# A two-layer mixer and mixture-of-experts trunk: three weight splits on VectorE, a split XT, contiguous tokens for the gather, one more buffer for experts

## The chip, the cores and the metric

The kernel runs on one core of a Trainium2 chip. The metric is the device time of one execution in microseconds, from its start to its end; a few runs are given with their median. A profiled execution has a time of its own.

## The reference

256 tokens of width 1024 pass through two layers. Each layer is a mixer and then a mixture of experts (MoE), both with a residual, and a last norm follows. All numbers are float32.

```python
for layer in range(DEPTH):                        # 2
    hn = rmsnorm(h, norm_mix[layer])
    h = h + (mixer_ab if layer == 0 else mixer_cd)(hn, ...)
    h = h + hier_moe(rmsnorm(h, norm_ffn[layer]), ...)
return rmsnorm(h, norm_final)

def hier_moe(xn, ...):                            # 4 groups of 8 experts
    # best group by xn @ w_group, best 2 experts in it by xn @ w_router
    for e in range(32):
        hid = silu(xf @ w_gate[e]) * (xf @ w_up[e])       # 1024 -> 256
        y = y + combine[:, e:e + 1] * (hid @ w_down[e])   # 256 -> 1024
```

`mixer_ab` projects hn to q, k, v, o, gates, gb, gc and x, runs an mLSTM with 4 heads, and beside it a short convolution, yc = gb * conv3(gc * x); both are concatenated and projected back. `mixer_cd` does the same with an S5 state space model and an HGRN2 recurrence. Every expert has three matrices of 1 MB, so the two MoEs read 192 matrices of 1 MB.

## The kernel before

Each engine has its own instruction list, written out by hand, and waits on semaphores. All loads of weights are issued by SyncE's queue (SP) in one fixed order. They go to `ring`, 12 slots of 1 MB, in order of use; the load of a slot waits for `done[s]`, which TensorE raises after its last read of the slot. Since SP's queue is in order, a load that waits holds up all loads behind it. Places outside the ring, named in `spare` (six in layer 0, seven in layer 1), take one matrix each, in memory that is free by then: numbers m = 0 to 95 count the matrices of a layer. In `spare` of layer 0 stand m = 8, 9, 10, 14, 16 and 17, in that of layer 1 m = 6, 8, 9, 10, 14, 16 and 18. `high` is the top of `arena`, `XTf` is XT, which is free once the routing logits are done. `free_spare` holds what each of these loads waits for.

**Mixer of layer 0.** XT is the transposed, normed input. 14 weight units (1024 x 256) are multiplied with it. Unit 0 is plain float32 (`project`); for units 1 to 13 the product is made of three fast products of rounded parts (`project_parts`): ScalarE rounds each half unit (`split_hi`), and GpSimd subtracts (L553, 26 half units) to give the rest, `ring_lo`. `XT_lo`, the rest of XT, lies in the same memory as XT, so VectorE may write it only after unit 0 has been multiplied (L1254, one instruction for all of XT). After unit 11 VectorE computes the convolution (L1305 to L1314), whose last result, rounded and split, is needed for the first output projection (L1524). The four output units are split by VectorE (`split_lo`, L875).

**MoE.** Eight quads of four experts each. For a quad, `gather` (L1569) multiplies the token matrix XN (stationary, 128 x 128 blocks) with one-hot matrices S (moving), 16 products that the profile shows as 32 instructions; VectorE scales the result into XG (`gathered`, L1171); `gate_or_up` (L1585) runs 4 gate and 4 up matrices against it; the hidden values (L1179) are transposed; `down` (L1617); `combine` (L1630). In TensorE's order: gather(0), then for each quad i: gate(i), up(i), gather(i+1), transposes, down(i), combine(i). XN has its 1024 columns numbered 8q + c (q the partition of XT, c the chunk), and the gather takes chunk c of it, so the weights of one product lie 8 floats apart:

```python
xc = XN[:, :, :].rearrange("p b (q c) -> p b c q", c=KC)
```

Before gather(0) come the norm (`norm_columns`, then `norm_rows`, which writes XN, L825), the routing logits on TensorE (L1545) and a chain of short VectorE instructions (`route`). `further_lists` and `further_blocks` are chains of short VectorE instructions as well, which work out blocks of tokens beyond an expert's 32 places; they stand in quad 0, the lists ahead of `hidden`, the blocks behind `transposed`. No further block arises with these inputs. In the last quad the four down matrices are loaded in halves.

GpSimd also zeroes A, a matrix of the mixer of layer 1 (L565), after the last write of H in the MoE of layer 0 (`h_ready` 4). `fin` is the weight of the final norm, 512 KB, loaded from ScalarE's queue.

## Time and profile before

| | us |
|---|---|
| three runs | 778.38, 773.63, 776.69 |
| median | 776.69 |
| the profiled execution | 778.33 |
| its span, on which all rows below are | 776.6 |
| TensorE matmuls busy | 686.7 |
| VectorE, ScalarE, GpSimd busy | 288.7, 160.4, 100.7 |
| data moved by DMA | 240.95 MB, mean 310 GB/s |

TensorE counts as busy while a matmul is in flight, and matmuls overlap, so the busy share says little; how far starts lie apart says more. Layer 0's mixer ends at about 145 us, its MoE at about 378; layer 1's mixer ends at about 537, its MoE at about 768.

### The profile page before, as it was taken

The numbers are of one execution on the slowest core, as the hardware profiler recorded it, in microseconds if no ns is written. First come the engines' busy times: TensorE is split into PE (matmuls) and PEld (weight loads), VectorE is DVE, ScalarE is ACT, GpSimd is POOL, SyncE is SP. The second block draws the span as 40 slices with busy tenths as digits, with TensorE's granted clock in tenths as the row PEclk, the third lists the DMA queues.
The fourth block names the chain that finished last, engine by engine and source line by source line (L and its number), as shares of the span: only waits on it lengthen the run. The fifth ranks groups of instructions, "written<-read, shape, count | busy, mean of one in ns | idle before, by whom it ended". The sixth has DMA issues, their size and how long they took to land.

```text
span 776.6 us, 13401 instructions
## 1 busy us (share of the span) xinstructions
PE 686.7 (88%) x5905; PEld 515.6 (66%) x5905; DVE 288.7 (37%) x694; ACT 160.4 (21%) x224; POOL 100.7 (13%) x68
## 2 busy tenths in 40 slices
PE   8899978999998698799699999779999987879885
PEld 6899967885666266465488877658766654636652
DVE  3401397534331516710419684464441101101103
ACT  4445334402200000003211122642000000000002
POOL 4586630000000000320000224100000000000000
PEclk9999998999999899989899999889999999889999
DMA  9999546739899999999994233246588999999993
GB/s 281 288 284 314 197 146 250 292 135 401 346 423 421 420 420 420 421 420 400 353 368 148 83 121 151 110 157 251 220 376 317 423 422 420 422 421 421 421 405 122
DMA packets 71383, 240.95 MB, mean 310 GB/s; under 512 B 15612, under 2 KB 40216, under 8 KB 47768
## 3 DMA queue, kind: packets, MB, share of 16 engines
q1 hardware_dynamic: 70168, 237.92, 79.1%
q10 hardware_dynamic: 1152, 2.11, 0.8%
q8 instruction: 50, 0.82, 0.4%
q14 instruction: 13, 0.11, 0.0%
HBM read 238.96 MB, written 1.05 MB: 309 GB/s over the span
## 4 chain that ended last, share of the span: by engine, by line
PE 51%; DMA 26%; DVE 11%; SPq 4%; ACT 2%; issue 2%; POOL 2%; POOLq 0%; DVEq 0%
DMA ring<-in_moe_w_up_dram 23%; PE pair L1585 11%; PE pair L1569 8%; PE pair L1729 8%; PE pair L1496 6%; PE pair L1524 4%; PE pair L1617 3%; DMA ring<-in_moe_w_down_dram 3%; SPq L458 2%; PE pair L1630 1%; SPq L455 1%; PE pair L1807 1%; SPq L453 1%; PE pair L1892 1%; PE bank L1630 1%
## 5 line engine op out<-in xcount | busy, mean ns | idle before, releaser
L1585 PE MATMUL pair<-ring,arena 128*32 128x256 f32 x1936 | 129.3, 414 | 31.8 <-DMA ring<-in_moe_w_up_dram 31.6
L1585 PEld LDWEIGHTS pair<-ring,arena 128*32 128x32 f32 x1936 | 72.4, 119 | 86.4 <-issue 55.1
L1569 PEld LDWEIGHTS pair<-arena,XN 128*128 128x128 f32 x512 | 122.9, 334 | 7.1 <-issue 5.9
L1569 PE MATMUL pair<-arena,XN 128*128 128x128 f32 x512 | 126.0, 406 | 1.0 <-DVE arena L1153 0.9
L1179 DVE TENSOR_TENSOR arena<-arena,pair 128x256 f32<-128x256 f32 x16 | 6.7, 421 | 188.2 <-PE pair L1585 188.2
L1617 PE MATMUL pair<-ring,arena 128*32 128x512 f32 x464 | 58.6, 595 | 11.5 <-DVE arena L1171 8.6
L553 POOL TENSOR_TENSOR ring_lo<-ring,hi_parts 128x1024 fp32r<-128x1024 f32 x26 | 62.2, 2401 | 41.9 <-ACT hi_parts L676 41.5
L624 ACT ACTIVATE arena<-pair 128x512 f32<-128x512 f32 x16 | 9.6, 598 | 268.5 <-PE pair L1617 268.5
L1729 PE MATMUL pair<-hi_parts 128*128 128x256 f32 x208 | 60.8, 292 | 4.2 <-DVE XT_lo L1254 2.1
L1171 DVE TENSOR_TENSOR arena<-pair,NW 128x512 f32<-128x512 f32 x32 | 22.1, 692 | 102.8 <-PE pair L1569 102.8
L676 ACT ACTIVATE hi_parts<-ring 128x1024 fp32r<-128x1024 f32 x42 | 43.6, 1052 | 37.5 <-PE pair L1729 22.1
L1496 PE MATMUL pair<-XT,ring 128*128 128x256 f32 x192 | 45.2, 393 | 0.0
L1729 PEld LDWEIGHTS pair<-hi_parts 128*128 128x128 f32 x208 | 41.3, 199 | 5.0 <-DVE arena L1305 2.3
L1729 PE MATMUL pair<-XT_lo,hi_parts 128*128 128x256 f32 x144 | 42.2, 293 | 0.0
L1729 PE MATMUL pair<-hi_parts,ring_lo 128*128 128x256 f32 x144 | 42.1, 292 | 0.0
L1617 PEld LDWEIGHTS pair<-ring,arena 128*32 128x32 f32 x464 | 16.9, 109 | 37.9 <-issue 26.6
L1496 PEld LDWEIGHTS pair<-XT,ring 128*128 128x128 f32 x192 | 37.0, 196 | 6.4 <-issue 0.8
L1630 PE MATMUL pair<-arena 128*128 128x512 f32 x64 | 34.4, 618 | 0.0
L1524 PE MATMUL pair<-hi_parts,mix_parts 128*128 128x512 f32 x80 | 28.8, 426 | 5.7 <-DVE ring_lo L875 5.7
L1630 PE MATMUL bank<-arena 128*128 128x512 f32 x64 | 32.7, 592 | 0.0
L556 POOL TENSOR_TENSOR COS<-iota,s 128x2048 f32<-128x2048 f32 x1 | 3.6, 3610 | 214.3 <-DVE chmask L1140 214.3
L1499 PE MATMUL pair<-ring,XT 128*128 128x256 f32 x128 | 29.6, 384 | 0.0
(427 smaller groups left out, 967.9 us busy)
## 6 DMA issues: line engine op xcount, KB each, us to landing
ring<-in_moe_w_gate_dram SPq DMA_DIRECT2D x62, 1024.0 KB, 15.8
ring<-in_moe_w_up_dram SPq DMA_DIRECT2D x59, 1024.0 KB, 17.7
ring<-in_moe_w_down_dram SPq DMA_DIRECT2D x50, 1024.0 KB, 14.7
ring<-in_ab_w_in_dram SPq DMA_DIRECT2D x14, 1024.0 KB, 11.1
ring<-in_cd_w_in_dram SPq DMA_DIRECT2D x10, 1024.0 KB, 12.4
ring<-in_moe_w_down_dram SPq DMA_DIRECT2D x16, 512.0 KB, 12.7
ring<-in_ab_w_out_dram SPq DMA_DIRECT2D x4, 1024.0 KB, 9.7
arena<-in_moe_w_down_dram SPq DMA_DIRECT2D x4, 1024.0 KB, 5.0
```

What stands on the lines that cost most here:

```text
L458: sp.dma_start(columns(to, 1), columns(src(2, (NQ - 1) * QE + r), 1)).then_inc(landed, 16)
L553: pool.tensor_tensor(w_lo, w, w_hi.bitcast(F32), ALU.subtract).then_inc(lo_ready, 1)
L676: sc.activation(w_hi, w, ACT.Copy).then_inc(hi_ready, 1)
L1171: v.tensor_tensor(XG[:, 4 * g:4 * g + 4, :], bank[g][:, :].rearrange("p (c t) -> p c t", t=P), NW[:, 2 * layer + 1, 4 * g:4 * g + 4].unsqu ...
L1496: ins = mm(ps[g], w[:, c, g * P:(g + 1) * P], XT[:, c, :], start=c == 0, stop=c == KC - 1)
L1499: ins = mm(ps[g], XT[:, c, g * P:(g + 1) * P], w[:, c, :], start=c == 0, stop=c == KC - 1)
L1524: ins = mm(bank[first + 2 * bb + n][:, :], m, w[:, cut_n], start=start and k == 0 and j == 0, stop=stop and k == 1 and j == 2)
L1569: ins = mm(bank[c // 4][:, (c % 4) * P:(c % 4 + 1) * P], xc[:, b, c, :], S[:, b], start=b == 0, stop=b == NB - 1)
L1585: ins = mm((up_ps if k else gate_ps)[cols_of[r], :], XG[:, c, cols_of[r]], w[:, c, :], start=c == 0, stop=c == KC - 1)
L1617: ins = mm(bank[n][cols_of[r], :], HT[:, c, cols_of[r]], w[:, c, n * 512:(n + 1) * 512], start=c == 0, stop=c == 1)
L1630: ins = mm(bank[4 + 2 * b + n][:, :], Q[:, b], Y[:, n * 512:(n + 1) * 512], start=start, stop=stop)
L1729: ins = mm(ps[g], wt, xs, start=cx == 0 and m == 0, stop=cx == KC - 1 and m == 2)
```

## The change

1. **Three splits on VectorE.** GpSimd makes 23 of the 26 splits of layer 0's input weights. The last three (q = 23, 24, 25: `LATE` and on) are VectorE's, one before the convolution and two between its steps.
2. **XT split in halves.** Unit 0 runs chunk by chunk, raises `xt_half` after four of eight chunks, and VectorE writes XT_lo in two instructions. Unit 1 starts with the first half; the second is waited for at q = 1.
3. **Contiguous tokens.** `norm_rows` of norms 1 and 3 reads H at a stride of 8 floats and writes XN in chunk order, and the gather reads 128 neighbouring floats.
4. **A third upper place.** Y of the MoE lies over the temporaries of the routing, which frees room for a third matrix in `high`. It takes m = 17 in both layers; XT takes m = 18 in both (layer 0: m = 17 before). Since Y overwrites the temporaries, `further_blocks` now stands directly behind `further_lists`, ahead of `hidden` of quad 0.
5. **fin in ET**, which is an expert's place in quad 0 of layer 1: its load is issued after quad 1 of layer 1 instead of after the logits.
6. **A is zeroed early**, without the wait for `h_ready` 4, right behind the phase arithmetic in the MoE of layer 0.
7. The scratch of a square in norm 3 is moved.

On VectorE, at the convolution of layer 0 (`arena<-pair,arena` is gc * x; the rows with PT are the taps, the last of each step multiplies with gb; `ring_lo<-ring,hi_parts` is a split), before:

```order
L1305 TENSOR_TENSOR arena<-pair,arena 128x2x256 x2
L1309 TENSOR_SCALAR arena<-arena,PT 128x256
L1311 SCALAR_TENSOR_TENSOR arena<-arena,PT 128x256 x2
L1314 TENSOR_TENSOR arena<-arena 128x256
L1309 TENSOR_SCALAR arena<-arena,PT 128x256
L1311 SCALAR_TENSOR_TENSOR arena<-arena,PT 128x256 x2
L1314 TENSOR_TENSOR arena<-arena 128x256
L1309 TENSOR_SCALAR arena<-arena,PT 128x256
L1311 SCALAR_TENSOR_TENSOR arena<-arena,PT 128x256 x2
L1314 TENSOR_TENSOR arena<-arena 128x256
L1309 TENSOR_SCALAR arena<-arena,PT 128x256
```

and now:

```order
L1315 TENSOR_TENSOR arena<-pair,arena 128x2x256 x2
L880 TENSOR_TENSOR ring_lo<-ring,hi_parts 128x1024
L1322 TENSOR_SCALAR arena<-arena,PT 128x256
L1324 SCALAR_TENSOR_TENSOR arena<-arena,PT 128x256 x2
L1327 TENSOR_TENSOR arena<-arena 128x256
L880 TENSOR_TENSOR ring_lo<-ring,hi_parts 128x1024
L1322 TENSOR_SCALAR arena<-arena,PT 128x256
L1324 SCALAR_TENSOR_TENSOR arena<-arena,PT 128x256 x2
L1327 TENSOR_TENSOR arena<-arena 128x256
L880 TENSOR_TENSOR ring_lo<-ring,hi_parts 128x1024
L1322 TENSOR_SCALAR arena<-arena,PT 128x256
L1324 SCALAR_TENSOR_TENSOR arena<-arena,PT 128x256 x2
```

The three splits stand before the first, second and third step of the convolution; behind them the rows go on as before.

On VectorE, in quad 0 of an MoE (`arena<-arena,pair` 128x256 is `hidden`, `pair,NW` is `gathered` of quad 1, the two COPY rows are `transposed`), before:

```order
L971 TENSOR_SCALAR arena<-arena 128x64
L972 SCALAR_TENSOR_TENSOR arena<-arena 128x64
L1179 TENSOR_TENSOR arena<-arena,pair 128x256
L1171 TENSOR_TENSOR arena<-pair,NW 128x512 x2
L1184 COPY arena<-pair 128x256
L1186 COPY arena<-pair 128x256
L977 TENSOR_TENSOR arena<-arena 128x64
L978 TENSOR_REDUCE arena<-arena 128x2
L980 SCALAR_TENSOR_TENSOR arena<-iota,arena 128x16 x2
```

and now (the end of `further_lists`, the first row of `further_blocks`, its last two, then quad 0 goes on):

```order
L976 TENSOR_SCALAR arena<-arena 128x64
L977 SCALAR_TENSOR_TENSOR arena<-arena 128x64
L982 TENSOR_TENSOR arena<-arena 128x64
...
L1000 TENSOR_SCALAR xid<-arena 128x16
L1001 CAST xid<-arena 128x1
L1184 TENSOR_TENSOR arena<-arena,pair 128x256
L1176 TENSOR_TENSOR arena<-pair,NW 128x512 x2
L1189 COPY arena<-pair 128x256
```

All 22 rows of `further_blocks` have moved ahead of `hidden`; before, its first row stood behind the second COPY.

On SP, the loads of layer 0's first quads (m = 11 is the first row), before:

```order
L455 DMA ring<-in_moe_w_down_dram 128x2048
L455 DMA ring<-in_moe_w_gate_dram 128x2048 x2
L455 DMA SIN<-in_moe_w_gate_dram 128x2048
L455 DMA ring<-in_moe_w_gate_dram 128x2048
L455 DMA COS<-in_moe_w_up_dram 128x2048
L455 DMA XT<-in_moe_w_up_dram 128x2048
L455 DMA ring<-in_moe_w_up_dram 128x2048 x2
```

and now:

```order
L457 DMA ring<-in_moe_w_down_dram 128x2048
L457 DMA ring<-in_moe_w_gate_dram 128x2048 x2
L457 DMA SIN<-in_moe_w_gate_dram 128x2048
L457 DMA ring<-in_moe_w_gate_dram 128x2048
L457 DMA COS<-in_moe_w_up_dram 128x2048
L457 DMA arena<-in_moe_w_up_dram 128x2048
L457 DMA XT<-in_moe_w_up_dram 128x2048
L457 DMA ring<-in_moe_w_up_dram 128x2048
L457 DMA ring<-in_moe_w_down_dram 128x2048 x4
```

m = 17 now goes to `arena` and m = 18 to XT; one up matrix fewer is loaded to the ring ahead of the down matrices of quad 1. In layer 1 m = 17 goes from the ring to `arena` in the same way.

The diff, cut to its core:

```diff
-        Y = cut(D)
...
         Q = cut(NB, P)
+        Y = arena[:, cut.at:cut.at + D]
...
-        high = [arena[:, room - (2 - j) * UNIT:room - (1 - j) * UNIT] for j in range(2)]
-        fin = cut(D)
+        high = [arena[:, room - (3 - j) * UNIT:room - (2 - j) * UNIT] for j in range(3)]
+        fin = ETf[:, 0:D]
...
-        spare = [{8: GTf, 9: high[0], 10: high[1], 14: SINf, 16: COSf, 17: XTf},
-                 {6: ETf, 8: GTf, 9: high[1], 10: high[0], 14: SINf, 16: COSf, 18: XTf}]
+        spare = [{8: GTf, 9: high[1], 10: high[2], 14: SINf, 16: COSf, 17: high[0], 18: XTf},
+                 {6: ETf, 8: GTf, 9: high[2], 10: high[1], 14: SINf, 16: COSf, 17: high[0], 18: XTf}]
...
+        LATE = OUT0 - 3
...
-                elif home is SINf or home is COSf:
+                elif home is SINf or home is COSf or home is high[0]:
...
-            for q in range(OUT0):
+            for q in range(LATE):
...
-            pool.wait_ge(h_ready, 4)
             pool.memset(A[:, :, :, :], 0.0).then_inc(a_zero, 1)
...
+                    if layer == 1 and i == 1:
+                        act.dma_start(fin, norm_final.rearrange("(o n) -> o n", o=1).to_broadcast([P, D]))\
+                            .then_inc(late_in, 16)
...
-            act.wait_ge(logit_psum, 2)
-            act.dma_start(fin, norm_final.rearrange("(o n) -> o n", o=1).to_broadcast([P, D]))\
-                .then_inc(late_in, 16)
...
+                    if k in (1, 3):
+                        v.tensor_scalar(XN[:, b, :].rearrange("p (c q) -> p c q", c=KC),
+                                        H[:, b, :].rearrange("p (q c) -> p c q", c=KC), rinv[:, j:j + 1], None, ALU.mult)\
+                            .then_inc(xn_ready, 1)
+                        continue
...
                         further_lists(layer)
+                        further_blocks(layer)
...
                     transposed(main, n0 + i)
-                    if i == 0:
-                        further_blocks(layer)
...
-            dve.wait_ge(done[plan0[0][2]], plan0[0][3])
-            v.tensor_tensor(XT_lo[:, :, :], XT[:, :, :], XT_hi.bitcast(F32), ALU.subtract).then_inc(xt_split, 1)
+            for h in range(2):
+                if h == 0:
+                    dve.wait_ge(xt_half, 1)
+                else:
+                    dve.wait_ge(done[plan0[0][2]], plan0[0][3])
+                half = slice(h * KC // 2, (h + 1) * KC // 2)
+                v.tensor_tensor(XT_lo[:, half, :], XT[:, half, :], XT_hi[:, half, :].bitcast(F32), ALU.subtract)\
+                    .then_inc(xt_split, 1)
...
+            split_lo(LATE)
             dve.wait_ge(x_used, 2)
             for j in range(NH):
+                if 0 < j < OUT0 - LATE:
+                    split_lo(LATE + j)
...
-                xc = XN[:, :, :].rearrange("p b (q c) -> p b c q", c=KC)
+                xc = XN[:, :, :].rearrange("p b (c q) -> p b c q", c=KC)
```

## Rows read from the trace of the kernel before

**Rows 1.** The page: GB/s in 40 equal slices of the span.

```profile
GB/s 281 288 284 314 197 146 250 292 135 401 346 423 421 420 420 420 421 420 400 353 368 148 83 121 151 110 157 251 220 376 317 423 422 420 422 421 421 421 405 122
```

**Rows 2.** The chain that ended last, parts of both MoEs: start, us, what.

```profile
156.31 7.89 PE pair L1569 x32
...
180.20 3.64 PE pair L1617 x32
...
187.47 7.04 PE pair L1585 x128
...
246.21 24.11 DMA ring<-in_moe_w_up_dram
...
547.39 7.87 PE pair L1569 x32
```

**Rows 3.** Windows: busy times, then granted clock, DMA share, GB/s.

```profile
156.00:164.00 8.00, 7.69 (x32) 7.70 (x32) 2.18 (x10) 0.00 (x0) 0.00 (x0) 0.79 0.02 5
156.00:172.00 16.00, 15.69 (x164) 12.59 (x164) 6.50 (x26) 0.38 (x1) 0.00 (x0) 0.89 0.21 74
188.00:212.00 24.00, 23.29 (x224) 15.09 (x216) 6.54 (x26) 4.66 (x9) 0.00 (x0) 1.00 0.87 344
548.00:564.00 16.00, 16.00 (x166) 12.89 (x166) 5.68 (x20) 0.38 (x1) 0.00 (x0) 1.00 0.49 183
580.00:604.00 24.00, 23.29 (x224) 15.15 (x220) 3.36 (x9) 1.58 (x3) 0.00 (x0) 1.00 0.76 298
```

**Rows 4.** The chain, two stretches with contiguous 128-wide weights.

```profile
147.16 3.51 PE pair L1545 x32
...
386.17 7.60 PE pair L1863 x64
```

**Rows 5.** Timeline near 22 us, VectorE.

```profile
18.42 3.62 DVE L1250 COPY prow<-logdt 16x64 f32<-16x64 f32 x2 [0.95 <-DMA prow<-in_hgrn_lb_dram]
...
22.23 2.29 DVE L1254 TENSOR_TENSOR XT_lo<-XT,hi_parts 128x2048 fp32r<-128x2048 f32 x1 [0.19 <-PE pair L1496]
```

**Rows 6.** Timeline, VectorE, end of layer 0's mixer.

```profile
104.38 5.05 DVE L1311 SCALAR_TENSOR_TENSOR arena<-arena,PT 128x256 f32<-128x256 f32 x2
...
109.81 0.35 DVE L1309 TENSOR_SCALAR arena<-arena,PT 128x256 f32<-128x256 f32 x1
...
111.58 0.35 DVE L1309 TENSOR_SCALAR arena<-arena,PT 128x256 f32<-128x256 f32 x1
...
117.45 2.46 DVE L875 TENSOR_TENSOR ring_lo<-ring,hi_parts 128x1024 fp32r<-128x1024 f32 x2
```

**Rows 7.** Timeline, GpSimd, same stretch.

```profile
101.79 7.37 POOL L553 TENSOR_TENSOR ring_lo<-ring,hi_parts 128x1024 fp32r<-128x1024 f32 x3 [7.49 <-ACT hi_parts L676]
```

**Rows 8.** Window: the first output projection of layer 0.

```profile
116.00:124.00 8.00, 5.18 (x12) 4.13 (x13) 7.58 (x9) 3.60 (x5) 0.00 (x0) 0.58 0.78 327
```

**Rows 9.** Timeline, VectorE, norm, routing and first quad of layer 0.

```profile
148.44 0.75 DVE L825 TENSOR_SCALAR XN<-H,rinv 128x1024 f32<-128x1024 f32 x1
...
150.76 0.67 DVE L905 SCALAR_TENSOR_TENSOR arena<-pair,rinv,rb 128x4 f32<-128x4 f32 x4 [0.68 <-PE pair L1545]
...
152.35 0.27 DVE L922 TENSOR_TENSOR arena<-arena 128x64 f32<-128x64 f32 x1
...
154.25 0.23 DVE L938 TENSOR_TENSOR arena<-arena 128x64 f32<-128x64 f32 x1
...
171.48 0.42 DVE L1179 TENSOR_TENSOR arena<-arena,pair 128x256 f32<-128x256 f32 x1 [3.05 <-PE pair L1585]
...
180.35 0.22 DVE L977 TENSOR_TENSOR arena<-arena 128x64 f32<-128x64 f32 x1
...
186.56 0.15 DVE L996 CAST xid<-arena 128x1 int32<-128x1 f32 x1
```

**Rows 10.** Timeline near 380 us: GpSimd and VectorE.

```profile
379.52 1.38 POOL L565 MEMSET arena<- 128x1536 f32 x1 [43.83 <-DVE H L1213]
...
380.00 1.44 DVE L825 TENSOR_SCALAR XN<-H,rinv 128x1024 f32<-128x1024 f32 x1
```

More of the change, by code:

```diff
@@ L234, in hybrid_trunk @@
         exf = cut(XB)
-        high = [arena[:, room - (2 - j) * UNIT:room - (1 - j) * UNIT] for j in range(2)]
-        fin = cut(D)
-        assert cut.at <= room - 2 * UNIT
+        high = [arena[:, room - (3 - j) * UNIT:room - (2 - j) * UNIT] for j in range(3)]
+        fin = ETf[:, 0:D]
+        assert cut.at <= room - 3 * UNIT
         XTf = XT[:, :, :].rearrange("p c t -> p (c t)")
-        spare = [{8: GTf, 9: high[0], 10: high[1], 14: SINf, 16: COSf, 17: XTf},
-                 {6: ETf, 8: GTf, 9: high[1], 10: high[0], 14: SINf, 16: COSf, 18: XTf}]
+        spare = [{8: GTf, 9: high[1], 10: high[2], 14: SINf, 16: COSf, 17: high[0], 18: XTf},
+                 {6: ETf, 8: GTf, 9: high[2], 10: high[1], 14: SINf, 16: COSf, 17: high[0], 18: XTf}]
         squares = [t.rearrange("p a b -> p (a b)") for t in (XT[:, :, :], XN[:, :, :])]
-        squares = [squares[0], squares[1], squares[0], arena[:, 4 * NH * T:6 * NH * T], squares[1]]
+        squares = [[t[:, b * D:(b + 1) * D] for b in range(NB)] for t in squares]
+        squares = [squares[0], squares[1], squares[0], [arena[:, 0:D], arena[:, 3 * NH * T:4 * NH * T]], squares[1]]
         pairs = [ctx.enter_context(nc.psum_tensor(f"pair{i}", [P, 2, 512], F32)) for i in range(3)]
@@ L338, in hybrid_trunk @@
         hi_ready, lo_ready, half_used = sem("hi_ready"), sem("lo_ready"), sem("half_used")
-        xt_split, x_used = sem("xt_split"), sem("x_used")
+        xt_split, x_used, xt_half = sem("xt_split"), sem("x_used"), sem("xt_half")
         out_lo_ready = sem("out_lo_ready")
@@ L425, in free_spare @@
                     sp.wait_ge(conv_ready, NH)
-                    if home is high[1]:
+                    if home is high[2]:
                         sp.wait_ge(hT_psum, NB)
@@ L429, in free_spare @@
                     sp.wait_ge(y_psum, NH)
-                elif home is high[1]:
+                elif home is high[2]:
                     sp.wait_ge(o_psum, NB)
@@ L597, in norm @@
                         act.wait_ge(h_ready, 2 * (k - 1) + b + 1)
-                    junk = squares[k][:, b * D:(b + 1) * D]
-                    a.then(sc.activation(junk, H[:, b, :], ACT.Square, accum_out=stat[:, j:j + 1]))
+                    a.then(sc.activation(squares[k][b], H[:, b, :], ACT.Square, accum_out=stat[:, j:j + 1]))
                     sc.activation(rms[:, j:j + 1], stat[:, j:j + 1], ACT.Sqrt, bias=cst[:, 0:1], scale=1.0 / D)\
@@ L1514, in out_parts @@
                         if b == 0:
-                            pe.wait_ge(out_lo_ready, q + k + 1 - OUT0)
+                            pe.wait_ge(out_lo_ready, q + k + 1 - LATE)
                         _, w_lo, w_hi = parts_of(q + k)
@@ L1718, in project_parts @@
                     q = 2 * (n - 1) + h
-                    pe.wait_ge(lo_ready, q + 1)
+                    if q == 1:
+                        pe.wait_ge(xt_split, 3)
+                    if q < LATE:
+                        pe.wait_ge(lo_ready, q + 1)
+                    else:
+                        pe.wait_ge(out_lo_ready, q + 1 - LATE)
                     w_hi = W_hi[:, q % HI].rearrange("p (c n) -> p c n", n=UC)
@@ L1739, in _ @@
                 if n == 0:
-                    project(ps, s, use, True)
+                    w = unit(s, use).rearrange("p (c n) -> p c n", c=KC)
+                    for c in range(KC):
+                        for g in range(2):
+                            ins = mm(ps[g], w[:, c, g * P:(g + 1) * P], XT[:, c, :], start=c == 0, stop=c == KC - 1)
+                        if c == KC // 2 - 1:
+                            ins.then_inc(xt_half, 1)
+                    ins.then_inc(done[s], 1)
                 else:
```

## The prediction

> **What bounds the kernel now.** I read the row of GB/s by slices first [rows 1]. Two long plateaus near 420 GB/s are the MoEs: there the loads set the pace, and the chain of waits runs through loads of 24 us [rows 2]. Between the plateaus the rate sinks as low as 83 GB/s. So a plateau ends when its bytes are through, and what shortens a layer is only what starts the plateau earlier or fills a gap of the queues ahead of it. The windows give these gaps [rows 3]: a DMA share of 0.21 over 156 to 172 us is 12.6 us idle, 0.87 over 188 to 212 is 3.1 us, in layer 1 0.49 of 16 us is 8.2 us and 0.76 of 24 us is 5.8 us. Together 15.7 us in layer 0 and 14.0 us in layer 1. In each gap SP waits for TensorE to give back ring slots, and in that stretch the chain is TensorE's alone [rows 2]: gather 7.9 us, gate and up 7.04, down 3.64, and 3.6 from the end of down(0) at 183.84 to the next gates at 187.47. Ahead of gather(0) every microsecond on the chain of the mixer or of the routing shifts all that follows.
>
> **The gather.** 32 instructions take 7.89 us at a granted clock of 0.79 and 7.87 us at 1.00 [rows 2, 3]. That is 246 ns each whatever the clock, so something else than the array limits it. Two stretches with contiguous stationary blocks of 128 x 128 float32 stand beside it: 32 in 3.51 us with 36 moving columns and 64 in 7.60 us with 128, part of them at the lower clock [rows 4]. That is 3.5 to 3.8 us for 32; I take 3.6. The transfer is direct, since shape, type and moving operand stay.
>
> A contiguous gather can feel the clock, which the strided one did not. In layer 0 the clock is 0.79 over 156 to 164, so 1.7 us of those 8 are lost (1.00 stands for 2.4 GHz, 0.50 for 1.2 GHz) [rows 3]; I charge them to the stretch. Layer 1 has 1.00 there.
>
> *Layer 0, on the old times.* Load m = 17 (now in the arena) and 18 (XT) no longer need a ring slot, so one more load of 1.05 MB, 2.5 us at 421 GB/s, fills the gap: the queues are busy until 158.6 instead of 156.1. Gate(0) ends at 156.3 + 3.6 + 3.5 + 1.7 = 165.1 (before at 167.7, and data flowed 1.0 us later, as the 12.6 us demand). The gap is 158.6 to 166.1, or 7.5 us. Then 13 loads wait in line until 198.6. Down(1), whose slots the next load needs, ends at 197.0: up(0) 168.6, gather(1) 172.2, down(0) from 174.4 (next part) to 178.0, combine 181.6, gate and up(1) 188.7, gather(2) 192.3, down(1) 193.4 to 197.0. With 1 us of latency it is just in time, and the second gap is gone. Gain 15.7 - 7.5 = **8.2 us**.
>
> *Layer 1.* The queues were busy until 551.6. One more load adds 2.5, and the 512 KB of fin, which were sent there, leave (1.2), so 552.9. Gate(0) ends at 547.4 + 3.6 + 3.5 = 554.5, data from 555.5: gap 2.6. Eight loads last until 575.4; gate(1) is done at 574.6 and is 0.2 late with the latency. Down(1) ends at 586.4, twelve loads at 585.6: gap 1.8. fin goes into this gap or behind it; its bytes are counted. Gain 14.0 - 4.6 = **9.4 us**. Beyond these gaps loads are ahead of TensorE, and a faster gather buys nothing: 12 of the 16 lie there or at the edge.
>
> **further_blocks ahead of hidden.** It lasts from 180.35 to 186.7, 6.4 us, and the lists end 4.2 us behind gather(0) (171.48 less 3.05 idle) [rows 9]. So hidden(0) can begin 10.6 us behind gather(0), while up(0) needs 7.0: the old gather(1) of 7.8 us would have covered it, the new one of 3.6 just covers it, but then hidden (0.4), gathered (1.4) and the copy (0.4) follow one another, and down(0) starts 1.2 us later than it could. That is in the times above. Only quad 0 pays.
>
> **norm_rows.** One of these took 0.75 us; VectorE was ready 0.68 us before the logits [rows 9]. Now H is read at a stride of 8 floats. Bounds: 0.75 us, if nothing changes, which is the only case without loss; and 1.23 us (a 128x1024 split with two operands, [rows 6]) times the gather's own 2.2, or 2.7 us. A row between them reads at that very stride: the product over 8 experts x 4 groups, 64 elements in 0.27 us, where 64 contiguous ones take 0.23 [rows 9]. From 1.23 us for 1024 and 0.23 for 64 an instruction has 0.16 us of fixed time, so the strided element takes 1.7 ns, and 1024 of them 1.9 us. I take this, as it is the one row with the stride. Per layer 2 x (1.9 - 0.75) - 0.7 = **1.6 us lost**, twice.
>
> **Convolution and splits.** GpSimd's three splits ran from 101.79 to 109.16 [rows 7], and in this time single steps of the convolution took 2.5 us which alone take 0.35 to 0.5 [rows 6]: the same tap pair is 5.05 us beside GpSimd; one whole step without it is 1.77 (109.81 to 111.58). The convolution ended at 111.58 + 3.5 = 115.1. Now three splits of 1.2 us and four steps of 1.77 end at 101.8 + 3.6 + 7.1 = 112.5: **2.6 us** gained, up to the first output projection. ScalarE's rounding for q = 23 and 24 comes in time; q = 25 follows a half unit of TensorE, and VectorE takes it at about 107.7. TensorE needs the three at about 104, 107 and 110, when they are there. If VectorE were late by a split, 1.2 us of this go.
>
> TensorE, which stands still until that projection, does so for 2.6 us less. Behind the pause the clock over 116 to 124 was 0.58, and TensorE was busy for 5.18 of these 8 us [rows 8]; at 1.2 GHz half of them, 2.6 us, are lost. A shorter pause may keep the clock: bounds 0 and 2.6, I take **1.3 us**.
>
> **XT in halves.** VectorE is busy until 22.04 with small copies, and XT_lo then takes 2.29 us [rows 5], for which TensorE waits. Half of it is enough now: **1.2 us**. What could eat it is a split of GpSimd that isn't ready, which would leave 0; the other end is the whole 2.3, if the copies came first.
>
> **A early.** The zeroing at 379.52 overlaps a norm row that takes 1.44 us instead of 0.75 [rows 10]: **0.7 us**. At its new place it lies on the plateau. The moved scratch costs nothing: ScalarE's squares keep their size.
>
> **Sum.** 1.2 + 2.6 + 1.3 + 8.2 - 1.6 + 0.7 + 9.4 - 1.6 = 20.2 us. The profiled execution took 778.33 (span 776.6), 1.6 above the median, so it becomes 758.1 and the median 776.69 becomes **756.5 us**.
>
> **A rule against it.** The Trainium skill ("Advanced Engine Details and Errata", Memory Cachelines) states that SBUF is read in lines of 16 bytes and that full speed needs two hits in a line; by it the gather's stride of 32 bytes is slow, as rows 2 show, but VectorE's new reading of H would be as slow, and by that the time is that of rival 1.
>
> **Rivals.** (1) *The stride only changes hands at full price.* Norm rows of 2.7 us: each layer loses 3.2 instead of 1.6, so 759.7. For it the ratio in the gather, against it the 0.27 us row. 17%. (2) *The stride isn't what slows the gather.* It stays at 7.8. Then the extra load only moves the gap: down(1) still ends at 207.1, the line of loads only runs dry 2.5 us sooner. Left are 1.2 + 2.6 + 1.3 + 0.7 - 3.2 = 2.6 us: 774.1. Against it stand rows 4. 8%. (3) *The clock stays up* in both stretches of layer 0 that I charged for it, the output projection (1.3 more) and gather(0) (1.7 more): 753.5. The routing's pauses ahead of gather(0) stay as they are, so only 10%. (4) *Slower than before:* the strided norm rows stand bare on the chain, four of them. At 7.0 us each they eat the other 23.4 us (4 x (7.0 - 0.75) - 1.4, up to rounding), at 8.9 the kernel is 1% slower. That is 6.7 ns an element, four times what the 0.27 us row gives. 2%. The forecast itself 60%; another 3% for several small misses that end between 763 and 769.
>
> **Range.** The low end takes rival 3 (3.0 less), norm rows without loss (3.2) and the spread of the runs, 2 us: 748. The high end is rival 1 without the clock's gain (1.3) and with that spread: 763. About 1% is what a measurement here can tell from no change, so faster, below 769, holds the forecast, rivals 1 and 3 and the small misses: 0.90; same 0.08; slower 0.02.
>
> **What would show it.** Right: 32 gather instructions in 3.5 to 3.8 us; a DMA gap of about 7 us ahead of layer 0's plateau and none at down(1); no convolution step above 0.5 us; norm rows near 1.9 us. Wrong: gathers above 5 us; a gap at down(1) of 3 us or more; TensorE waiting for a split of VectorE near 104 to 110 us; the rate on the plateaus below 420 GB/s, which no term allows for.

## The result and the profile after

Before 776.67 us (median of 4, 773.63 to 778.38), after **747.78 us** (median of 4, 746.01 to 748.77): ratio 0.963, 95% interval 0.9594 to 0.9665, faster. The gain is 28.9 us where I had summed 20.2, and the time lies just below my range. The profiled execution took 747.36 us, its span is 745.6.

The page of the kernel after has this row of GB/s by 40 slices; against [rows 1] the even part of the first plateau begins in slice 10 instead of 12, with 18.6 us to a slice, and the slice of 346 ahead of it is gone:

```profile
GB/s 277 314 268 292 269 144 308 304 225 423 421 421 421 420 421 421 420 421 392 351 370 172 79 124 139 118 165 258 324 411 375 423 422 421 421 420 421 421 403 107
```

The chain that ended last, in the kernel after, at the two first gathers (start, us, what):

```profile
149.56 3.85 PE pair L1582 x32
...
166.12 3.64 PE pair L1630 x32
...
173.39 7.04 PE pair L1598 x128
...
525.85 3.85 PE pair L1582 x32
```

The gather fell from 7.89 and 7.87 us to 3.85 [rows 2]. The DMA gaps, by windows of the kernel after (us; busy time and count of each engine; granted clock, DMA share, GB/s):

```profile
148.00:164.00 16.00, 15.52 (x203) 12.31 (x201) 12.07 (x50) 0.38 (x1) 0.00 (x0) 1.00 0.54 195
164.00:212.00 48.00, 45.40 (x457) 24.83 (x457) 17.48 (x71) 10.22 (x17) 0.00 (x0) 1.00 1.01 421
528.00:540.00 12.00, 12.00 (x173) 8.89 (x172) 9.87 (x39) 0.38 (x1) 0.00 (x0) 1.00 0.70 268
560.00:572.00 12.00, 11.29 (x109) 5.22 (x111) 2.25 (x7) 1.19 (x2) 0.00 (x0) 1.00 0.91 347
```

Layer 0: 0.46 of 16 us is 7.4 us, and nothing is idle from 164 to 212, so the gap at down(1) is gone. Layer 1: 3.6 and 1.1 us. [Rows 3] had 15.7 and 14.0. The clock behind the first gather is 1.00 here, not 0.79. The same stretch of the kernel after, profiled a second time (c_after, where gather(0) starts at 147.04 us):

```profile
144.00:160.00 16.00, 15.15 (x197) 11.74 (x197) 11.81 (x55) 1.87 (x3) 0.00 (x0) 1.00 0.61 225
```

Here the gap is 0.39 of 16 us, or 6.2 us. The first profile has a stretch at the lower clock at 144 us, in the routing, and its gather(0) starts 0.9 us later behind the mixer than c_after's, while the queues run dry as late behind it in both.

VectorE at the start and in the convolution (start, length, engine and line, operation, what it waited for):

```profile
18.64 1.11 DVE L1254 COPY prow<-logdt 16x64 f32<-16x64 f32 x2 [1.26 <-DMA prow<-in_hgrn_lb_dram]
19.68 1.21 DVE L1263 TENSOR_TENSOR XT_lo<-XT,hi_parts 128x1024 fp32r<-128x1024 f32 x1
22.15 2.05 DVE L1263 TENSOR_TENSOR XT_lo<-XT,hi_parts 128x1024 fp32r<-128x1024 f32 x1 [1.27 <-PE pair L1761]
...
103.45 1.22 DVE L880 TENSOR_TENSOR ring_lo<-ring,hi_parts 128x1024 fp32r<-128x1024 f32 x1
104.59 0.35 DVE L1322 TENSOR_SCALAR arena<-arena,PT 128x256 f32<-128x256 f32 x1
104.97 1.00 DVE L1324 SCALAR_TENSOR_TENSOR arena<-arena,PT 128x256 f32<-128x256 f32 x2
106.01 0.42 DVE L1327 TENSOR_TENSOR arena<-arena 128x256 f32<-128x256 f32 x1
...
140.56 1.16 DVE L825 TENSOR_SCALAR XN<-H,rinv 128x1024 f32<-128x1024 f32 x1
...
141.83 1.15 DVE L825 TENSOR_SCALAR XN<-H,rinv 128x1024 f32<-128x1024 f32 x1
```

The pair of taps that took 5.05 us takes 1.00 [rows 6]. The strided norm rows take 1.16 us, not the 1.9 that I had put down.

**By stages.** I cut every profile at the same four rows: the start of the last residual row of the first mixer, of the first one of layer 0's experts, of the third one of the second mixer, and of the first one of layer 1's experts. These are the rows of the kernel after (last two numbers: first and last start):

```profile
L899 DVE TENSOR_TENSOR H<-H,pair x4: 680/683/690, 134.0 to 137.4; 128x512 f32<-128x512 f32 x4
...
L1217 DVE TENSOR_TENSOR H<-H,pair x2: 679/684/689, 360.2 to 360.8; 128x512 f32<-128x512 f32 x2
...
L899 DVE TENSOR_TENSOR H<-H,bank x2: 679/684/689, 514.1 to 514.7; 128x512 f32<-128x512 f32 x2
...
L1217 DVE TENSOR_TENSOR H<-H,pair x2: 682/684/687, 736.8 to 737.4; 128x512 f32<-128x512 f32 x2
```

| profile of | mixer 0 | experts 0 | mixer 1 | experts 1 |
|---|---|---|---|---|
| before | 145.3 | 231.7 | 158.7 | 232.1 |
| before, again (c_before) | 143.5 | 232.0 | 158.2 | 232.2 |
| b_xthalves | 140.8 | 232.8 | 154.6 | 232.2 |
| b_contig | 145.5 | 224.6 | 156.1 | 221.7 |
| a_strided | 134.5 | 231.6 | 156.5 | 233.9 |
| a_poolsplits | 141.3 | 222.0 | 158.4 | 222.7 |
| a_wholext | 141.5 | 222.4 | 157.7 | 222.8 |
| a_zerolate | 135.8 | 222.4 | 156.9 | 222.8 |
| a_twoplaces | 137.4 | 225.0 | 156.0 | 222.5 |
| a_twoplaces_early | 135.9 | 225.4 | 155.8 | 223.6 |
| a_warm | 134.3 | 222.0 | 164.7 | 222.9 |
| a_warm_one | 135.8 | 221.0 | 157.1 | 222.6 |
| a_swap | 134.8 | 223.5 | 156.3 | 222.9 |
| a_swap_warm | 134.5 | 222.0 | 156.2 | 222.9 |
| after | 137.4 | 222.8 | 153.9 | 222.7 |
| after, again (c_after, c_after2) | 135.8, 137.4 | 222.0, 223.7 | 156.1, 156.6 | 222.8, 222.6 |

Names with b_ start from the kernel before, with a_ from the one after; each is described below. None of them changes what is computed.

### The profile page after: what moved, and what is told of

Same layout as the page of the kernel before. It is cut to its first block, busy times and chain, and to the rows that moved or that the text cites. A ratio compares the mean times of both kernels' runs of the same rounds, so it can differ in the third digit from the quotient of the medians.

```text
span 745.6 us, 13401 instructions
## 1 busy us (share of the span) xinstructions
PE 628.9 (84%) x5905; PEld 455.8 (61%) x5905; DVE 292.7 (39%) x698; ACT 160.2 (21%) x224; POOL 95.3 (13%) x65
## 4 chain that ended last, share of the span: by engine, by line
PE 46%; DMA 28%; DVE 14%; SPq 5%; ACT 3%; issue 2%; POOL 2%; POOLq 0%; DVEq 0%
DMA ring<-in_moe_w_up_dram 25%; PE pair L1598 10%; PE pair L1747 8%; PE pair L1509 5%; PE pair L1537 4%; PE pair L1630 3%; PE pair L1582 3%; DMA ring<-in_moe_w_down_dram 3%; SPq L455 2%; SPq L460 2%; PE pair L1643 2%; DVE ring_lo L880 1%; SPq L457 1%; PE pair L1831 1%; PE bank L1643 1%
## 5 line engine op out<-in xcount | busy, mean ns | idle before, releaser
L1598 PE MATMUL pair<-ring,arena 128*32 128x256 f32 x1904 | 138.8, 438 | 62.2 <-DMA ring<-in_moe_w_up_dram 44.6
L1598 PEld LDWEIGHTS pair<-ring,arena 128*32 128x32 f32 x1904 | 78.1, 125 | 120.9 <-issue 95.0
L1582 PEld LDWEIGHTS pair<-arena,XN 128*128 128x128 f32 x512 | 58.4, 192 | 6.9 <-issue 5.8
L1582 PE MATMUL pair<-arena,XN 128*128 128x128 f32 x512 | 61.4, 278 | 0.9 <-DVE arena L1158 0.9
L555 POOL TENSOR_TENSOR ring_lo<-ring,hi_parts 128x1024 fp32r<-128x1024 f32 x23 | 57.0, 2488 | 28.2 <-ACT hi_parts L679 27.9
L1630 PEld LDWEIGHTS pair<-ring,arena 128*32 128x32 f32 x464 | 17.0, 109 | 37.4 <-issue 26.2
L1509 PE MATMUL pair<-XT,ring 128*128 128x256 f32 x160 | 36.3, 383 | 0.0
L622 ACT ACTIVATE arena<-pair 128x256 f32<-128x256 f32 x16 | 6.1, 383 | 127.1 <-PE pair L1598 127.1
L1509 PEld LDWEIGHTS pair<-XT,ring 128*128 128x128 f32 x160 | 29.9, 190 | 4.7 <-issue 0.4
```

The source lines that it names most:

```text
L555: pool.tensor_tensor(w_lo, w, w_hi.bitcast(F32), ALU.subtract).then_inc(lo_ready, 1)
L1509: ins = mm(ps[g], w[:, c, g * P:(g + 1) * P], XT[:, c, :], start=c == 0, stop=c == KC - 1)
L1582: ins = mm(bank[c // 4][:, (c % 4) * P:(c % 4 + 1) * P], xc[:, b, c, :], S[:, b], start=b == 0, stop=b == NB - 1)
L1598: ins = mm((up_ps if k else gate_ps)[cols_of[r], :], XG[:, c, cols_of[r]], w[:, c, :], start=c == 0, stop=c == KC - 1)
L1630: ins = mm(bank[n][cols_of[r], :], HT[:, c, cols_of[r]], w[:, c, n * 512:(n + 1) * 512], start=c == 0, stop=c == 1)
```

## The experiments

Medians are of 4 or 5 runs each (c_before: 10); the kernel before, on the same chips, took 776.3 to 778.1.

**Both kernels again.** No edit.

> The kernel before, unchanged, run a second time with a profile of its own. The two profiles at hand end 31.0 us apart, of which I can lay 20.2 us to the steps that I summed and about 4.9 us to the second mixer, where nothing was changed. Theory C (the 4.9 us are chance): the low-clock stretches of 25.5, 404.4 and 489.8 to 527 us lie elsewhere in this second profile, and the time from the end of the first layer's residual rows to the end of the second mixer's differs by 2 us or more from the 153.25 us of the first profile (382.49 to 535.74). Theory D (they come from the change, which shifts where the clock falls): the stretches lie within 1 us of where they lay, and that time is 153.2 within 0.5 us.

> The changed kernel, unchanged, run a second time with a profile of its own. Theory C (chance): its low-clock stretches lie elsewhere than at 65.5, 113.2, 144.0, 222.5, 253.2 and 280.5 us, and the second mixer takes 2 us more or less than the 148.4 us of the first profile (365.65 to 514.05). Theory D (they belong to the program): same places within 1 us and 148.4 within 0.5 us. In both the time stays within 746 to 749 us.

776.76 and 748.04 us (ratio 0.9653, interval 0.9608 to 0.9698). Some stretches at the lower clock are gone: c_before has none at 25 us, c_after none at 65 and at 144 us, where the first profile of the change lost 1.0 us in the routing. Most of the others stay where they were, but for a shift of at most 5 us. Counted as in these expectations, the second mixer of the changed kernel took 150.6 us, 2.2 more than in its first profile, that of the kernel before 152.7, 0.6 less. So theory C holds for the changed kernel's time; for the kernel before its bound of 2 us was missed, and the time is near theory D's. What differs is how long the clock stays low: in the second mixer 10.2 us in the first profile of the change and 17.0 in c_after, 23.8 in the first profile of before and 20.4 in c_before. The second mixer is the same code in all kernels here (but for the zeroing and a_warm's added matmuls); it took 154.6 to 158.7 us in four profiles of the before kind (mean 156.9) and 153.9 to 158.4 in twelve of the after kind without a_warm (mean 156.5). Its time follows the low clock in both kinds: 153.9 us with 10.2 us of it, 154.6 with 13.6, 155.8 to 156.2 with 17.0 (five profiles), 156.3 to 158.4 with 20.4 (eight), 158.7 with 23.8. The 4.8 us between the two first profiles are therefore mostly the spread of single runs; the plain pairs (158.7 and 158.2 against 153.9, 156.1 and 156.6) would still leave room for 2 or 3 us.

**The gather's stride**, taken back in the kernel after, and alone in the kernel before:

```diff
 a_strided:
-                    if k in (1, 3):
-                        v.tensor_scalar(XN[:, b, :].rearrange("p (c q) -> p c q", c=KC),
-                                        H[:, b, :].rearrange("p (q c) -> p c q", c=KC), rinv[:, j:j + 1], None, ALU.mult)\
-                            .then_inc(xn_ready, 1)
-                        continue
-                xc = XN[:, :, :].rearrange("p b (c q) -> p b c q", c=KC)
+                xc = XN[:, :, :].rearrange("p b (q c) -> p b c q", c=KC)
 b_contig: the same lines the other way, in the kernel before
```

> The changed kernel with the old order of the tokens: the norm rows write contiguous halves again and the gather takes its weights at a stride of eight elements. Theory A (the stride makes the gather slow, and the blocks' DMA gap then opens anew in each layer): gather blocks of 32 matmuls go from 3.8 back to 7.9 us, 4 us in the first and again 4 us later in each layer, less the norm rows' few tenths: 17 to 22 us in all, 765 to 770 us. Rival B (the third place and the early blocks would have closed the gap by themselves): each layer loses only the first gather's 4 us, about 8 us in all, 756 us. Rival C (the stride is not what slows the gather): 748 us.

> The kernel before with nothing but the contiguous tokens: the norm rows write them in pairs and the gather reads 128 neighbouring ones. It has two upper places and late blocks. Theory A (the stride is worth most of the change by itself): gather blocks of 3.8 us, the first gather of each layer 4 us shorter and the third one 4 us shorter again unless the DMA queues set the end there: 761 us if all of it is gained, 769 us if the gap behind the second block stays where the DMA queues left it and only the first 4 us of each layer are won. Rival C (not the stride): 776 to 777 us.

767.09 us (ratio to before 0.9906, interval 0.9872 to 0.994) and 759.06 (0.9801, 0.9761 to 0.9841): 19.1 us lost against c_after and 17.6 gained. Rivals B and C fall; b_contig lies 2 us below its theory A. The costliest groups, of a_strided and of b_contig (busy, mean ns; idle before):

```profile
L1577 PE MATMUL pair<-arena,XN 128*128 128x128 f32 x512 | 126.0, 406 | 1.5 <-DVE arena L1153 1.5
```

```profile
L1574 PE MATMUL pair<-arena,XN 128*128 128x128 f32 x512 | 61.4, 278 | 0.9 <-DVE arena L1158 0.9
```

Windows of a_strided show that the gaps open again, behind the first one more in layer 0 and two more in layer 1:

```profile
144.00:160.00 16.00, 15.53 (x166) 12.70 (x169) 8.50 (x37) 0.67 (x2) 0.00 (x0) 0.89 0.37 141
190.00:200.00 10.00, 9.29 (x55) 4.41 (x58) 5.42 (x24) 4.09 (x8) 0.00 (x0) 1.00 0.52 197
536.00:552.00 16.00, 16.00 (x166) 12.89 (x167) 9.45 (x38) 0.38 (x1) 0.00 (x0) 1.00 0.53 207
564.00:572.00 8.00, 8.00 (x128) 4.41 (x130) 0.00 (x0) 0.38 (x1) 0.00 (x0) 1.00 0.66 236
578.00:588.00 10.00, 9.29 (x53) 5.04 (x53) 2.24 (x7) 1.19 (x2) 0.00 (x0) 1.00 0.45 165
```

0.63 x 16 + 0.48 x 10 = 14.9 us in layer 0 and 7.5 + 2.7 + 5.5 = 15.7 in layer 1, about as wide as before (15.7 and 14.0). With the strided gather the third place and the early blocks gain 0.6 us in the experts of layer 0 and lose 1.7 in layer 1.

**The third upper place and the early blocks.** In a_twoplaces both are taken out, in a_twoplaces_early the place alone (Y then has memory of its own again; the diff is cut):

```diff
-  spare = [{8: GTf, 9: high[1], 10: high[2], ..., 17: high[0], 18: XTf}, ...]
+  spare = [{8: GTf, 9: high[0], 10: high[1], ..., 17: XTf}, ...]
 a_twoplaces also:
-  further_lists(layer); further_blocks(layer)
+  further_lists(layer)
   transposed(main, n0 + i)
+  if i == 0: further_blocks(layer)
```

> The changed kernel without the third upper place and with the further blocks taken up late again, so that beside the contiguous tokens nothing is left of the change in the experts. Theory A (my sum: the DMA queues stand empty behind the two blocks until the gather is done, and what the third place saves is that gap): each layer's experts take about 2 us longer than with it, 222.5 to 224.5 us, 752 us in all. Rival (the contiguous tokens are all that counts in the experts): 748 us within 1. The kernel before with only contiguous tokens took 224.6 us for the first layer's experts and 221.7 for the second's, which speaks for a number between the two.

> The changed kernel without the third upper place, but with the further blocks taken up early, as the change has it. The kernel with neither took 750.7 us, 2.7 more than with both, all of it in the first layer's experts (225.0 against 222.4 us). Theory A (the third place's load of 2.5 us is what those 2.7 us are; early blocks only delay down(0) by 1.2 us, which is off the chain once loads set the pace): 750.7 us within 1. Rival (early blocks are the gain, by bringing what follows gather(1) forward): 748 us.

750.73 us (ratio 0.9673, interval 0.9645 to 0.9701) and 752.50 (0.9686, 0.9657 to 0.9715). The place is worth about one load in layer 0: 225.0 and 225.4 us against 222.4, the mean of ten. In layer 1 it gives nothing that shows beside a_twoplaces (222.5 against 222.6 to 222.9), and b_contig, with late blocks, two places and the last norm's weights loaded early, is shorter still by 1.1 us than the kernel after and by 0.8 than a_twoplaces. The load of these weights (fin) is the step of the change in these experts that the last two don't share (beside the scratch of a square); b_contig issues it behind the logits, where it fills part of the gap: 0.72 of 16 us from 536 us are busy there, 0.62 of 16 us from 528 us in a_twoplaces, 4.5 against 6.1 us idle. So loading fin late may cost layer 1 part of a microsecond; no run changes that load alone. Early blocks alone seem to cost 1.1 us there (223.6 against 222.5), as one profile each says; the medians cannot tell them apart. The third place with late blocks was not tried: it needs the memory that these blocks still read.

**XT's low half**, whole again in the kernel after (a_wholext), and in halves alone in the kernel before (b_xthalves):

```diff
 a_wholext:
-            for h in range(2):
...
-                v.tensor_tensor(XT_lo[:, half, :], XT[:, half, :], XT_hi[:, half, :].bitcast(F32), ALU.subtract)\
-                    .then_inc(xt_split, 1)
+            dve.wait_ge(xt_half, 1)
+            dve.wait_ge(done[plan0[0][2]], plan0[0][3])
+            v.tensor_tensor(XT_lo[:, :, :], XT[:, :, :], XT_hi.bitcast(F32), ALU.subtract).then_inc(xt_split, 1)
```

> The changed kernel with VectorE's low half of the transposed rows made by one instruction again; the order of matmuls stays. Theory A (what TensorE waits for ahead of the first unit's low products is that instruction's end): the second unit starts 1.2 us later, 749.2 us. Theory B (the start of the kernel gained 2.4 us only because VectorE's copies of the permutation rows no longer stood behind GpSimd's splits): the second unit stays within 0.5 us of 22.2 us and the time at 748.

> The kernel before with XT's low half made in two instructions and nothing else. My forecast gave this 1.2 us (775.4). Undoing it in the changed kernel cost 4.1 us, of which the trace shows 2.6 as the second unit's start (24.8 instead of 22.2 us) and about 1.7 as a stretch at the lower clock that follows the pause at 25 us. Theory A (it is worth as much alone): second unit at 22.2 us, 772.5 to 774 us. Rival (it needs the faster copies of the changed kernel): second unit at 23.6 us, 775.4 us.

752.14 us (0.9683, 0.9652 to 0.9714), 4.1 above the kernel after, and 770.83 (0.9917, 0.9889 to 0.9945), 6.0 below the kernel before. The mechanism of theory A holds in both, and I expected too little: mixer 0 is 5.2 us longer in the one (against a mean of 136.3) and 4.0 shorter in the other (against 144.8). VectorE in c_before, then in b_xthalves:

```profile
18.62 1.07 DVE L1250 COPY prow<-logdt 16x64 f32<-16x64 f32 x2 [1.29 <-DMA prow<-in_hgrn_lb_dram]
22.22 2.29 DVE L1254 TENSOR_TENSOR XT_lo<-XT,hi_parts 128x2048 fp32r<-128x2048 f32 x1 [2.53 <-PE pair L1496]
```

```profile
19.52 1.21 DVE L1259 TENSOR_TENSOR XT_lo<-XT,hi_parts 128x1024 fp32r<-128x1024 f32 x1
22.15 1.88 DVE L1259 TENSOR_TENSOR XT_lo<-XT,hi_parts 128x1024 fp32r<-128x1024 f32 x1 [1.43 <-PE pair L1751]
```

In c_before the copies are done at 19.69, and VectorE stands idle for 2.53 us, but XT_lo starts at 22.22 all the same: it waits for unit 0 on TensorE, not for the copies. In halves the first is done at 20.73, beside unit 0, and TensorE's unit 1 starts at 22.2 us without a pause instead of at 24.8. Behind the pause the clock can fall, as windows of a_wholext show; the kernel after has 1.00 in both:

```profile
22.00:26.00 4.00, 1.58 (x9) 1.41 (x8) 2.53 (x2) 3.80 (x5) 0.00 (x0) 0.85 1.10 348
26.00:30.00 4.00, 4.00 (x27) 4.00 (x27) 3.10 (x7) 1.25 (x3) 0.00 (x0) 0.72 1.10 348
```

That is 0.15 x 4 + 0.28 x 4 = 1.7 us of full clock lost. It was so in three of the four profiles with XT_lo in one piece, and in none of the thirteen with halves. The fourth is c_before, with the same pause of 2.4 us, and against it the first mixer of b_xthalves is 2.7 us shorter, about the 2.6 of the start alone.

**All splits on GpSimd**, as before:

```diff
-  LATE = OUT0 - 3
+  LATE = OUT0
-  split_lo(LATE)
```

> The changed kernel with all 26 weight splits on GpSimd again, as before; the rest of the change stays. Theory A (VectorE's convolution and its own splits waited for the port that GpSimd held): the convolution's step of 128x512 takes 2.5 and 5 us again instead of 0.4 and 1.0, and the first out projection starts 2.6 to 3.0 us later: 750.6 to 751.0 us, with the rest of the convolution as the trace of before had it. Rival (the convolution would have ended in time anyway, the out projection waits for its input): 748 us.

753.13 us (0.9699, 0.9671 to 0.9728), 5.1 above. VectorE's taps in it:

```profile
97.72 2.53 DVE L1321 TENSOR_SCALAR arena<-arena,PT 128x256 f32<-128x256 f32 x1
100.28 5.05 DVE L1323 SCALAR_TENSOR_TENSOR arena<-arena,PT 128x256 f32<-128x256 f32 x2
```

The first output projection starts at 114.72 us instead of 111.83, 2.9 us later and so within the 2.6 to 3.0 that were expected; the time I expected, 750.6 to 751.0, left out the clock behind the longer pause, which does the rest. Windows of a_poolsplits, then of a_warm_one (below):

```profile
112.00:116.00 4.00, 1.28 (x3) 1.12 (x4) 3.77 (x4) 3.50 (x5) 0.00 (x0) 0.69 1.01 424
116.00:120.00 4.00, 4.00 (x11) 3.03 (x11) 3.90 (x6) 0.00 (x0) 0.00 (x0) 0.50 0.49 209
```

```profile
112.00:116.00 4.00, 4.00 (x18) 3.23 (x18) 3.90 (x5) 1.66 (x2) 0.00 (x0) 1.00 1.02 426
116.00:120.00 4.00, 4.00 (x24) 3.34 (x23) 3.17 (x4) 1.88 (x4) 0.00 (x0) 1.00 0.68 236
```

A granted clock of 0.50 is 1.2 GHz. All five profiles with TensorE's pause of 5.67 us have such a stretch of 6.8 us behind it, six of the seven with a pause of 2.92 us one of 3.4, and the five with a pause of 1.4 to 1.9 us or a filled one none.

**A zeroed late**, as before:

```diff
+  pool.wait_ge(h_ready, 4)
   pool.memset(A[:, :, :, :], 0.0).then_inc(a_zero, 1)
```

> The changed kernel with A zeroed by GpSimd only after the first layer's residual rows are done, as before. My forecast put 0.7 us on this step: 748.7 us. What the trace of the change shows speaks for nothing: VectorE's second norm row waits for ScalarE's squares now, and those end when they ended before, so 748.0 us. The time of the second mixer (153.9 and 156.1 us in the two profiles of the change, 158.2 and 158.7 before) should lie within 153.5 to 157 us; 158 us or more would say that the early zeroing is what shortened it.

748.43 us (0.9643, 0.962 to 0.9665), 0.4 above 748.04: nothing that can be told, and its second mixer took 156.9 us, inside the expected 153.5 to 157. Why it gains nothing is shown by a_warm, next.

**Pauses filled.** Unread matmuls of 128x128 at three places (a_warm), at one (a_warm_one), the weights' step moved (a_swap), and both (a_swap_warm):

```diff
+  keep_warm(12, bank[4])          # a_warm, a_warm_one; 5 in a_swap_warm
   pe.wait_ge(copied0, 12)
...
+  keep_warm(32, bank[3])          # a_warm
   norm(2)
...
 a_swap, a_swap_warm, VectorE (and ScalarE in the same way):
+  split_lo(OUT0)
   mix_part(1, MT0, MT_hi, MT0_lo, NH, 2 * NH)
-  split_lo(OUT0)
```

> The changed kernel with matmuls that nobody reads put into three pauses of TensorE: 12 ahead of the first output projection, 32 ahead of the second mixer's norm and 16 in its outputs. Nothing of the computation is changed. In the profiles of one kernel the second mixer takes 153.9 us with 10.2 us at the lower clock in it and 156.1 with 17.0, in that of another 158.2 with 20.4. Theory A (pauses bring the lower clock, and it costs a third of its length there): with the pauses filled 2 to 4 us go, 744 to 746 us. Rival (the added matmuls stand in the way of what they wait for, or the clock falls elsewhere): 748 to 750 us.

> The changed kernel with 12 unread matmuls of 128x128 (2.84 us) in TensorE's pause of 2.92 us ahead of the first output projection, and nothing more. Theory A (the shorter pause still costs a stretch at the lower clock behind it, 3.4 us long in the one profile of the change and in the other): the projection no longer has it, the first mixer ends 1.5 us earlier and the time is 746.5 us. Rival (the time comes back in other pauses): 748 us.

> The changed kernel with one step moved: ScalarE rounds the first output weights before the mixed rows instead of behind them, and VectorE takes their low half in the 1.12 us in which it now waits for ScalarE. TensorE waits at 110.3 to 111.8 us for this low half, which stood last. Theory A: the first output projection starts 1.1 us earlier, 746.9 us, and 745.5 us if the shorter pause keeps the clock too. Rival (the next low half is then what is late, or ScalarE's rounding waits for its slot): 748 us.

> The same with five unread matmuls (1.2 us) in what is left of the pause. Theory A: 1.1 us from the order and 1.5 us from the clock, 745.4 us. Rival (they don't add up, since a pause of 1.8 us keeps the clock by itself): as the kernel with the order alone.

> The changed kernel once more, as the base for the three others on this chip: 748 us within 1. Its second mixer, counted from the end of the first layer's experts, took 153.9 and 156.1 us in the two profiles so far; a third value inside 153.5 to 157 us says that the spread of one kernel is as wide as what I had seen between the kernel before and after.

a_warm 752.36 us (0.9682), slower than the kernel after by 4.3, and my fault: the 32 matmuls take 10.0 us. TensorE and VectorE in it, at the end of layer 0:

```profile
361.81 10.02 PE L1484 MATMUL pair<-ones 128*128 128x128 f32 x64 [4.65 <-issue]
```

```profile
359.37 0.75 DVE L830 TENSOR_SCALAR XN<-H,rinv 128x1024 f32<-128x1024 f32 x1
```

No row of another engine holds them back, and yet they start 4.65 us behind the experts' last matmul. The kernels before and after, at the same place, show the same pause, and their profiles put it down to VectorE's norm row (4.82 us in a_zerolate):

```profile
382.49 3.68 PE L1483 MATMUL pair<-ident,XN 128*128 128x128 f32 x16 [4.69 <-DVE XN L825]
```

```profile
365.65 3.32 PE L1496 MATMUL pair<-ident,XN 128*128 128x128 f32 x16 [4.67 <-DVE XN L830]
```

But the first norm row, the one that TensorE needs there, was done at 360.12 in a_warm, 1.7 us before TensorE ran on. Between the two lie a register load (the number of further blocks) and the branches that leave the experts' code. So something in TensorE's own instruction stream holds this place, and a norm row that is 0.7 us faster gains nothing there. Sixteen of the seventeen profiles show this pause at 4.58 to 4.82 us. The other one is c_after2:

```profile
364.16 0.75 DVE L830 TENSOR_SCALAR XN<-H,rinv 128x1024 f32<-128x1024 f32 x1
...
365.31 3.57 PE L1496 MATMUL pair<-ident,XN 128*128 128x128 f32 x16 [3.36 <-DVE XN L830]
```

Here TensorE ran on after 3.36 us, 0.40 behind the end of the first norm row (364.91), so in such an execution the row itself may set the start. Why the pause was shorter this once is open.

The other four, on one chip: a_warm_one 746.88, a_swap 747.18, a_swap_warm 747.56, c_after2 747.03 us, with ratios 0.9603 to 0.9616, each known to 0.0023 either way. None can be told from the kernel after. In the profiles the steps did what they should (with the moved step the projection starts at 110.84 us, behind 1.91 us of pause; in the three kernels mixer 0 takes 134.5 to 135.8 us against 136.3), but the 1 to 2 us are within what the other stages vary by. The changed kernel stays the best that I can show.

## Why the prediction was right and where it was wrong

The direction, what the gather's stride costs and what the gaps of the DMA queues are worth held. The sum was too small, and in two steps (XT in halves, A early) I had the wrong wait. The means of the stages over the profiles that have the same code in them, against my terms:

| stage | before | after | gain | forecast |
|---|---|---|---|---|
| mixer 0 | 144.8 | 136.3 | 8.5 | 5.1 |
| experts 0 | 232.2 | 222.4 | 9.8 | 6.6 |
| mixer 1 | 156.9 | 156.5 | 0.4 | 0.7 |
| experts 1 | 232.2 | 222.8 | 9.4 | 7.8 |
| sum | | | 28.1 | 20.2 |

Of the 7.9 us between the sums, 3.4 are the first mixer's (2.8 of it XT in halves), 3.0 the norm rows of both layers, and 1.7 fit the clock that I charged to layer 0's experts; the second mixer gave 0.3 less than forecast.

*XT in halves: 1.2 forecast, about 4 measured.* This step failed: the wait in it was wrong. I took VectorE to be what held the first half back, from one row of 3.62 us that was long in that execution [rows 5]; c_before shows it at 1.07 us with XT_lo no earlier. What I named "the other end", the whole 2.3 us, was the likely case and missing from my range, and the clock behind this pause (1.7 us where it fell) I did not cost at all. The norm rows and the clock behind gather(0), further down, missed by as much, but their better ends stood in the range; this one did not.

*Convolution and splits: 2.6 forecast, 2.9 measured; the clock behind it 1.3 forecast.* Together they were 3.9, and mixer 0 bears out 4.5 (8.5 less 4.0); undone, 5.0 in the profile and 5.1 in the median. Right in mechanism, a little small.

*Gather and gaps: right in mechanism, with luck in the numbers.* 3.85 us for 3.6; gaps of 7.4 and 4.7 us for 7.5 and 4.6; none at down(1). But my 7.5 contained 1.7 us of clock behind gather(0) that did not come; without it I would have had 5.8, and c_after shows 6.2. The 7.4 of the first profile goes for the most part with the low clock in its routing, which I had not foreseen. In layer 1 the parts were 2.6, 0.2 and 1.8 in the forecast and 3.6 and 1.1 in the profile. Rival 2 is dead. The third place gave its load of 2.5 us in layer 0 only. In layer 1 the gaps' total held, but not by that part: b_contig without the place has the shortest experts of all.

*Clock behind gather(0): 1.7 us charged, 0 found* in any profile with the contiguous gather. This part of rival 3 came true; the other, at the output projection, did not, since six of seven profiles with a pause of 2.92 us still have a low stretch there.

*Norm rows: 1.6 us a layer forecast, 0.1 by the measured row.* 2 x (1.16 - 0.75) - 0.68 = 0.14. Rival 1 lay further off still. I had scaled from a row of 64 elements [rows 9], where a difference of 0.04 us between two short instructions was to carry the price of a stride. The strided row measures 1.16 us, 1.1 ns an element against 0.7 contiguous. I had read the rule of 16-byte lines in the Trainium skill ("Advanced Engine Details and Errata", Memory Cachelines) as one price for every engine. The rows agree that the stride costs VectorE something, 1.16 us against 0.75 or 1.5 times, but not the gather's 7.89 against 3.85 or 2.05 times; here the measurement decides.

On the splits, the Trainium skill ("Advanced Engine Details and Errata", VectorE Performance Modes) says that GpSimd shares VectorE's second port and that their instructions block each other there. The rows agree with that: a tap takes 2.53 us beside GpSimd's splits and 0.35 without them.

*A early: 0.7 us forecast, nothing found*, because the norm row was not what TensorE waited for, as a_warm shows. The trace of before already held it: the norm row ended at 381.44 [rows 10], and TensorE started at 382.49. The Trainium skill ("Runtime: NRT & Kernel Launch", Instruction fetch mechanics) states that a taken branch to code outside the pages at hand stalls the fetch; 4.65 us with no wait fits that, though no run here isolates the branch from the register load beside it, and c_after2 had 3.36.

What stays open: the medians gained 28.6 to 31.0 us on the several chips and the stages 28.1; b_xthalves gained 6.0 where its first mixer has 4.0 (its profile has another 2.3 in the second mixer, with 13.6 us at the lower clock; but its four runs lie within 0.8 us of each other, so chance alone is a weak answer); and the 1.1 us that late blocks have over early ones in layer 1 rest on one profile each.

## What to carry to other kernels

When a pause on the bounding engine is removed, cost the work that runs at the lower clock behind it as well: here pauses of 2.4 to 5.7 us mostly drew another 1.7 to 3.4 us after them. Before sizing a step by what an engine was doing ahead of it, check that this engine, and not a semaphore further up, is what sets the start; a second profile of the kernel before tells that from one long row. And an uncertain end that is written down belongs in the range.

## What the hardware showed

- Weight loads of 128 x 128 float32 at a stride of 8 elements cost the gather 7.9 us per 32 instructions, and 3.85 contiguous; the same stride on VectorE's input cost 0.4 us per 1024 elements, the difference between 0.75 and 1.16 us.
- TensorE ran on 4.58 to 4.82 us behind its last matmul of layer 0's experts in sixteen profiles, in one of them (a_warm, 4.65) with nothing to wait for; the profile names VectorE's norm row for it in the others. In the seventeenth it was 3.36.
- The low-clock stretches of one program differ from profile to profile, some in whether they come at all, some in their length (3.4 or 6.8 us). A stage bound by TensorE varies with them: the second mixer took 153.9, 156.1 and 156.6 us in three profiles of one kernel, with 10.2, 17.0 and 20.4 us at the lower clock. One bound by loads, layer 1's experts, varied by 0.2.
